# Gate/up pairs on one core: two matmuls that share a weight tile issued as one of 512 columns, in three of seven products

### What is the reference?

```python
D_MODEL = 1024; SEQ = 512; DEPTH = 1; D_FF = 2816

def hybrid_layer(x, w_in, ..., w_gate, w_up, w_down):
    hn = rms_norm(x, g_pre_mix)
    proj = hn @ w_in
    ...        # two kinds of attention and a short convolution, from slices of proj
    x = x + rms_norm(mixed @ w_out, g_post_mix)
    h2 = rms_norm(x, g_pre_ffn)
    ff = (jax.nn.silu(h2 @ w_gate) * (h2 @ w_up)) @ w_down
    return x + rms_norm(ff, g_post_ffn)
```

### Which lines change?

In the products P1 (form A11), P6 (S2) and P2 (A12), the matmuls hi·hi and hi·lo, which use the same weight tile `form_hi`, become one matmul: its moving operand is the `hi` strip and the `lo` strip of 256 columns each, now allocated in one tensor (`hn_hl`, `tok_hl`), and its result fills all 512 columns of a bank, the two terms side by side. The matmul lo·hi stays at 256 columns and adds to the left half. The halves must be added afterwards: P1 by ScalarE (copies the right half) and VectorE (new `sum_p1`), P6 by a second addition inside `sum_v6`, and the sum P1 + P2 by ScalarE's copy to `sp_c11` and VectorE's new `sum_c11`, from which SiLU reads. P2 waits for `p1_done` in place of `s1_done`. The product of SiLU and up (`product_of`) moves from the middle of VectorE's turn to behind `sum_c11`.

```diff
-        hn_hi = at("hn_hi", o, [P, KT, SEQ], F32R)
-        hn_lo = at("hn_lo", o + 16 * KB, [P, KT, SEQ], F32R)
+        hn_hl = at("hn_hl", o, [P, 2, KT, SEQ], F32R)
+        hn_hi, hn_lo = hn_hl[:, 0, :, :], hn_hl[:, 1, :, :]
+        sp_c11 = at("sp_c11", o + 17 * KB, [P, HALF])
...
-        tok_hi = at("tok_hi", o, [P, 4, HK, HALF], F32R)
+        tok_hl = at("tok_hl", o, [P, 2, 4, HK, HALF], F32R)
+        tok_hi, tok_lo = tok_hl[:, 0, :, :, :], tok_hl[:, 1, :, :, :]
         tok_f = at("tok_f", o + 16 * KB, [P, 4, HK, HALF])
-        tok_lo = at("tok_lo", o + 16 * KB, [P, 4, HK, HALF], F32R)
...
-                nc.scalar.copy(sp_s1[:, :], bank[:, SBANKS[par][0], 0:HALF]).then_inc(s1_done, 1)
+                nc.scalar.copy(sp_s1[:, :], bank[:, SBANKS[par][0], HALF:SEQ]).then_inc(s1_done, 1)
 
             def silu_first(q, par):
 
                 act_e.wait_ge(prod, q * 7 + (P2 + 1))
+                if not isinstance(q, int) or q >= 1:
+
+                    act_e.wait_ge(silu_done, q * 2 + (PLAIN - 1))
+                nc.scalar.copy(sp_c11[:, :], bank[:, SBANKS[par][0], HALF:SEQ]).then_inc(c11_kept, 1)
+                act_e.wait_ge(c11_done, q + 1)
                 act_e.wait_ge(act_done, q + 1)
-                nc.scalar.activation(silu_g[:, par, 0:HALF], bank[:, SBANKS[par][0], 0:HALF], ACT.Silu
-                                     ).then_inc(silu_done, 1)
+                nc.scalar.activation(silu_g[:, par, 0:HALF], sp_c11[:, :], ACT.Silu).then_inc(silu_done, 1)
...
+            def sum_p1(q, par):
+
+                dve.wait_ge(s1_done, q + 1)
+                nc.vector.tensor_tensor(sp_s1[:, :], bank[:, SBANKS[par][0], 0:HALF], sp_s1[:, :], ALU.add
+                                        ).then_inc(p1_done, 1)
+
+            def sum_c11(q, par):
+
+                dve.wait_ge(c11_kept, q + 1)
+                nc.vector.tensor_tensor(sp_c11[:, :], bank[:, SBANKS[par][0], 0:HALF], sp_c11[:, :], ALU.add
+                                        ).then_inc(c11_done, 1)
+
             def sum_v6(q, par):
 
-                dve.wait_ge(s1_done, q + 1)
+                dve.wait_ge(p1_done, q + 1)
                 dve.wait_ge(prod, q * 7 + (P6 + 1))
-                nc.vector.tensor_tensor(sp_v6[:, :], bank[:, SBANKS[par][1], 0:HALF], sp_s1[:, :], ALU.add
-                                        ).then_inc(post, 1)
+                wide = bank[:, SBANKS[par][1], :]
+                nc.vector.tensor_tensor(sp_s1[:, :], wide[:, 0:HALF], sp_s1[:, :], ALU.add).then_inc(v6_half, 1)
+                dve.wait_ge(v6_half, q + 1)
+                nc.vector.tensor_tensor(sp_v6[:, :], wide[:, HALF:SEQ], sp_s1[:, :], ALU.add).then_inc(post, 1)
...
                     fourth_sum(q + 1, 1 - par)
-                if before:
-                    product_of(q - 1, 1 - par)
+                sum_p1(q, par)
                 sum_v6(q, par)
...
+                sum_c11(q, par)
+                if before:
+                    product_of(q - 1, 1 - par)
                 up_first(q, par)
...
+            def wide_product(bank_no, par, form, mv, first):
+
+                for k in range(HK):
+                    mh, m_hl = mv(k)
+                    nc.tensor.matmul(bank[:, bank_no, :].rearrange("p (two n) -> p two n", two=2),
+                                     form_hi[par][:, form, k, :], m_hl, start=first and k == 0, stop=False,
+                                     skip_group_check=True)
+                    mm = nc.tensor.matmul(bank[:, bank_no, 0:HALF], form_lo[par][:, form, k, :], mh, start=False,
+                                          stop=k == HK - 1, skip_group_check=True)
+                mm.then_inc(prod, 1)
...
+            def direct_wide(k0, c0):
+                return lambda k: (hn_hi[:, k0 + k, c0:c0 + HALF], hn_hl[:, :, k0 + k, c0:c0 + HALF])
...
+            def tokens_wide(n):
+                return lambda k: (tok_hi[:, n, k, :], tok_hl[:, :, n, k, :])
...
                 if not first_pair:
-                    pe.wait_ge(silu_done, q * 2 + (PLAIN - 3))
+                    if not isinstance(q, int):
+                        pe.wait_ge(c11_done, q - 1)
...
-                block_product(a_bank, par, A11, direct(0, 0), True)
+                wide_product(a_bank, par, A11, direct_wide(0, 0), True)
...
-                block_product(b_bank, par, S2, tokens(T2), True)
+                wide_product(b_bank, par, S2, tokens_wide(T2), True)
...
-                pe.wait_ge(s1_done, q + 1)
-                block_product(a_bank, par, A12, direct(HK, 0), False)
+                pe.wait_ge(p1_done, q + 1)
+                wide_product(a_bank, par, A12, direct_wide(HK, 0), False)
...
```

More of the change, by code:

```diff
@@ L396, in hybrid_block @@
         s1_done = sem("s1_done")
+        p1_done = sem("p1_done")
+        c11_kept = sem("c11_kept")
+        c11_done = sem("c11_done")
+        v6_half = sem("v6_half")
         post = sem("post")
@@ L1830, in down_group @@
                 return mm
-            pe.wait_ge(silu_done, 2 * LAST_Q + PLAIN - 1)
+            pe.wait_ge(c11_done, LAST_Q)
             pe.wait_ge(post, 5 * LAST_Q)
@@ L1836, in _ @@
                 if n == 1:
-                    pe.wait_ge(silu_done, 2 * LAST_Q + PLAIN + 1)
+                    pe.wait_ge(c11_done, SP_PAIRS)
                     pe.wait_ge(post, 5 * SP_PAIRS)
```

### What did one profiled run look like?

The page is one execution under the profiler, slowest core; times in us unless marked ns, Lnnn a source line. Parts: engine busy times, 40 slices in busy tenths (PEclk is TensorE's granted clock), DMA queues, the critical chain, the costliest instruction groups (busy, mean ns, idle before and its releaser), DMA issues.

```text
span 583.5 us, 9854 instructions
## 1 busy us (share of the span) xinstructions
PE 573.6 (98%) x3517; PEld 511.9 (88%) x3517; DVE 459.5 (79%) x740; ACT 314.6 (54%) x520; POOL 127.5 (22%) x136
## 2 busy tenths in 40 slices
PE   7999999999999999999999999999999999999996
PEld 5878888888888878899999999999999998888884
DVE  4768888888768864779888887978798678888787
ACT  7636666566544544547353544445363465547752
POOL 1111011132200010063423223242423004344100
PEclk9999999999999999999999999999999999999999
DMA  7643433334123470302232313232231449999833
GB/s 296 179 151 111 120 94 108 125 92 127 55 74 120 137 285 36 109 37 72 77 141 77 140 72 144 72 110 106 102 113 72 144 151 286 261 215 205 163 144 144
DMA packets 27322, 76.82 MB, mean 132 GB/s; under 512 B 3194, under 2 KB 3194, under 8 KB 27292
## 3 DMA queue, kind: packets, MB, share of 16 engines
q1 hardware_dynamic: 18204, 54.83, 26.8%
q0 software_dynamic: 9088, 21.61, 16.9%
HBM read 69.06 MB, written 4.22 MB: 126 GB/s over the span
## 4 chain that ended last, share of the span: by engine, by line
PE 96%; DMA 1%; DVE 1%; ACT 1%; issue 0%; SPq 0%; DVEq 0%; ACTq 0%
PE bank L1765 12%; PE bank L1764 12%; PE bank L1763 12%; PE bank L1511 11%; PE bank L1513 11%; PE bank L1512 11%; PE bank L1817 6%; PE bank L1821 6%; PE bank L1819 6%; PE bank L1645 3%; PE bank L1633 2%; PE bank L1557 2%; PE bank L1623 1%; PE bank L1621 1%; DMA x_sb<-in_x 1%; PE bank L1604 1%
## 5 line engine op out<-in xcount | busy, mean ns | idle before, releaser
L1765 PE MATMUL bank<-tok_hi,form_lo 128*128 128x256 f32 x320 | 90.6, 283 | 0.0
L1764 PE MATMUL bank<-tok_lo,form_hi 128*128 128x256 f32 x320 | 90.6, 283 | 0.0
L1763 PE MATMUL bank<-tok_hi,form_hi 128*128 128x256 f32 x320 | 90.6, 283 | 0.0
L1511 PE MATMUL bank<-hn_hi,w_hi 128*128 128x512 f32 (+2 forms) x200 | 78.8, 394 | 0.1
L1513 PE MATMUL bank<-hn_hi,w_lo 128*128 128x512 f32 (+2 forms) x200 | 77.0, 385 | 0.0
L1512 PE MATMUL bank<-hn_lo,w_hi 128*128 128x512 f32 (+2 forms) x200 | 76.8, 384 | 0.0
L1765 PE MATMUL bank<-hn_hi,form_lo 128*128 128x256 f32 x240 | 67.9, 283 | 0.0
L1764 PE MATMUL bank<-hn_lo,form_hi 128*128 128x256 f32 x240 | 67.9, 283 | 0.0
L1763 PE MATMUL bank<-hn_hi,form_hi 128*128 128x256 f32 x240 | 67.9, 283 | 0.0
L1763 PEld LDWEIGHTS bank<-tok_hi,form_hi 128*128 128x128 f32 x320 | 61.4, 192 | 0.0
L1764 PEld LDWEIGHTS bank<-tok_lo,form_hi 128*128 128x128 f32 x320 | 61.4, 192 | 0.0
(11 more groups left out here) (199 smaller groups left out, 1394.2 us busy)
## 6 DMA issues: line engine op xcount, KB each, us to landing
raw<-in_w_in_units SPq DMA_DIRECT2D x24, 512.0 KB, 3.4
raw<-in_w_gate_units SPq DMA_DIRECT2D x22, 512.0 KB, 3.3
raw<-in_w_up_units SPq DMA_DIRECT2D x22, 512.0 KB, 4.2
down_x<-in_w_down POOLq DMA_DIRECT2D x15, 512.0 KB, 11.6
down_y<-in_w_down SPq DMA_DIRECT2D x10, 512.0 KB, 11.6
raw<-in_w_out SPq DMA_DIRECT2D x8, 512.0 KB, 3.3
q_lh<-q_hl POOLq DMA_DIRECT2D x12, 256.0 KB, 2.8
down_x<-in_w_down SPq DMA_DIRECT2D x5, 512.0 KB, 4.3
```

What stands on the lines that cost most here:

```text
L1511: nc.tensor.matmul(out_ap, sh, mh, start=first, stop=False)
L1763: nc.tensor.matmul(out_ap, sh, mh, start=first and k == 0, stop=False, skip_group_check=True)
L1764: nc.tensor.matmul(out_ap, sh, ml, start=False, stop=False, skip_group_check=True)
L1765: mm = nc.tensor.matmul(out_ap, sl, mh, start=False, stop=k == HK - 1, skip_group_check=True)
```

### How long did it take before?

| | before |
|---|---|
| median of three runs | 585.53 us (585.16 to 588.19) |
| the profiled execution's own time | 585.19 us |
| its span in the profile | 583.5 us |
| TensorE (PE) busy | 573.6 us, 98% of the span |
| VectorE (DVE) busy | 459.5 us, 79% |
| ScalarE (ACT) busy | 314.6 us, 54% |
| GpSimd (POOL) busy | 127.5 us, 22% |
| granted TensorE clock, mean | 0.998 of full speed |

### Did it help?

The edit cost 0.69% of the run time.

| | before | after |
|---|---|---|
| median | 585.70 us (6 runs) | 589.86 us (6 runs, 588.91 to 591.77) |
| ratio after to before | | 1.0069, 95% interval 1.0052 to 1.0087 |
| profiled execution, its span | 585.19 us, 583.5 us | 588.91 us, 587.2 us |
| TensorE (PE) busy | 573.6 us | 575.0 us |
| VectorE (DVE) busy | 459.5 us | 495.2 us |

The change made the kernel slower by 4.2 us. The profiled spans differ by 3.7 us, and the pair stage alone by 3.5 us.

What follows compares the result with a forecast made beforehand. The prediction took TensorE to bound the pair stage, with the added VectorE and ScalarE work fitting into gaps; 240 replacements saving 15.1 ns each give 3.6 us, so 581.8 us, range 580.7 to 583.9.

Steps and rivals of the forecast that it cites:

- The strongest way to the other side: Pair stage: VectorE's turn grows to some 10.3 us against 10.0, 20 pairs take 5 us longer, 590 us; slower: chance 0.05.
- The gain of a wide matmul: TensorE, pair stage: each 512-column matmul replacing two of 256 saves 15.1 ns, 240 of them 3.6 us.
- The cost of the additions: VectorE, pair stage: three more 128x256 additions, about 0.35 us apart, some 1.1 us a pair, fitting its idle time.
- The cost of the moved product: VectorE, behind sum_p1: ScalarE's copy, sum_c11 and the product fill the gap 339.68 to about 340.9; up addition slips a tenth.
- The room: VectorE, pair stage: idle times before the up and gate additions of 1.17 and 1.21 us would hold the added work.
- Where TensorE would wait: TensorE at P2: its new wait is met early, sum_p1 ending near 335.5, P2 starting about 2.5 us later; no waits expected.

### Why was the prediction wrong?

The forecast was 581.8 us, a gain of 3.6 us on 585.53 us (its own sum gives 581.9), with TensorE free of waits; measured were 589.86 us against 585.70. The strongest way to the other side that the prediction named, VectorE's turn (its series of operations for one pair) growing to some 10.3 us so that 590 us result, came true in its size: two turns last 20.58 us in the profile after the change, 10.29 us each, where a pair took 10.08 us before. Its reason did so only in part: the added exchanges alone fit into the turn, as the main cause shows.

**The main cause.** VectorE became the bound of the pair stage: it is busy for 49.17 of 50 us (41.13 before), and TensorE waits at the sixth product, P4, until `sum_v67` has read the bank, nine waits of 0.53 us, 4.8 us in all. Two parts of the change do this together. The added additions take the room, and operations stretched by GpSimd's weight sums overrun it. With GpSimd's sums cut to 8 of 128 columns (the other columns left out) and all else of the change in place, the pair stage fell from 205.1 to 200.3 us. With the product alone put back in its old place it took 203.2 us (587.92 us in all). With the product alone moved in the kernel before it stayed at 201.6 us (586.11 us in all, unchanged). So of the 4.8 us from 205.1 to 200.3, putting the product back recovers 1.9. The other 2.9 come with the meetings that are left then, of `form_lo` (1.17 us on average) and the first weight sum of a turn (1.06 us), both 0.68 us where the sums were cut. No run puts the product back and cuts the sums as well, so how the 2.9 us divide is not shown.

**The gain of a wide matmul: right in sign, mis-sized.** The forecast took 2 x 119.3 - 223.5 = 15.1 ns for each of 240 replacements, 3.6 us, with the 223.5 ns read in the down stage. Both figures divide a window by its count of records. Such a count takes in every record that overlaps the window, so it is a little too high: the 40 us window in the down stage counts 179 and holds 177 starts. By their starts, matmuls of 512 columns follow each other in the down stage after 0.2267 us (1.36 us for six):

```profile
539.80 0.39 PE L1817 MATMUL bank<-dw_hi,da_hi 128*128 128x512 f32 x1
...
540.48 0.39 PE L1817 MATMUL bank<-dw_hi,da_hi 128*128 128x512 f32 x1
...
541.16 0.39 PE L1817 MATMUL bank<-dw_hi,da_hi 128*128 128x512 f32 x1
```

Those of 256 columns follow after 0.1200 us (7.20 us for the sixty from 332.01 to 339.21, lines at the end of this section). That makes 13.3 ns and 3.2 us. In the pair stage a wide matmul and the narrow one behind it take 0.353 us, so the wide one takes about 0.235 us. Where TensorE was again the bound, with small sums on GpSimd, the pair stage was 200.3 us against 201.6, with one wait of 0.54 us left in the first pair: the matmuls themselves gain 1.8 us, about 7.6 ns each. Giving the moving operand in one run of 512 columns left 0.353 us; putting four wide matmuls behind one another gave 0.2325 us each, and 0.5 us over the stage. Neither two strips nor alternation explains most of the difference to the down stage; its cause stays open. The mis-sized gain makes the forecast 1.8 us too low; it does not turn a gain into a loss.

**The cost of the additions: somewhat too low.** The forecast was some 1.1 us a pair. The three additions from `sum_p1` on take 1.34 us where one took 0.33, and `sum_c11` another 0.33: 1.34 us added. Each passes its result to the next through a semaphore, and the steps are 0.54 and 0.46 us long instead of 0.33.

**The cost of the moved product: the step that failed.** The forecast had it fill VectorE's gap at its old duration, 0.68 us. In the new place it takes 1.45 us. GpSimd's two weight sums are released by an operation of VectorE's own turn, the third `form_lo`, so they run at the end of the turn in every pair. The product reads both operands from SBUF, as they do, and ends 0.55 us after the sum that was running when it started. The profile before had the warning, at the very place to which the product moved (VectorE, then GpSimd):

```profile
328.92 1.67 DVE L1300 TENSOR_TENSOR form_lo<-raw,form_hi 128x512 fp32r<-128x512 f32 x1
330.77 0.42 DVE L1359 TENSOR_TENSOR up_sb<-bank,sp_v 128x256 f32<-128x256 f32 x1 [0.18 <-PE bank L1765]
...
328.75 1.29 POOL L631 TENSOR_TENSOR sum_f<-raw 128x512 f32<-128x512 f32 x1 [6.83 <-DVE form_lo L1300]
330.00 1.74 POOL L632 TENSOR_TENSOR sum_f<-raw,raw 128x512 f32<-128x512 f32 x1
```

Every second `form_lo` of 512 columns took 1.67 us instead of 0.68. The Trainium skill, "SBUF — State Buffer", section "Who interferes with whom", says that a VectorE instruction with two SBUF inputs and a GpSimd instruction that reads SBUF contend, and that the ports they share are an exclusive lock. By that rule, putting the product beside GpSimd's sums lengthens it; the trace agrees, with 1.45 against 0.68 us.

**The room: read in one turn of two.** The forecast counted VectorE's idle times before the up and the gate addition as 1.17 and 1.21 us. The first is that long only in every second turn; in the others it is 0.18 us, as the line at 330.77 shows. On average a turn of the kernel before has 1.84 us of idle time (6.8 and 11.6 us in ten turns), not 2.38.

**Where TensorE would wait: the wrong wait was looked at.** The new wait of the fifth product, P2, for `sum_p1` is met early, as forecast: `sum_p1` ends at 337.45 in the profile after the change, and P2 starts at 338.14. But the old wait of P4 for `sum_v67` had only 1.60 us of room before. There the first matmul of a pair started at 332.01 and that of P4 at 339.21, and `sum_v67` ended at 337.61:

```profile
332.01 0.28 PE L1763 MATMUL bank<-hn_hi,form_hi 128*128 128x256 f32 x1
...
339.21 0.28 PE L1763 MATMUL bank<-tok_hi,form_hi 128*128 128x256 f32 x1
...
337.19 0.42 DVE L1346 TENSOR_TENSOR sp_v<-bank,sp_v 128x256 f32<-128x256 f32 x1
```

After the change `sum_v67` comes 5.55 us behind the start of VectorE's turn instead of 5.21 us: the additions put 1.0 us ahead of it, and the product's move took 0.6 us away. The larger part is the late start of the turn, 1.94 us behind the first matmul of the pair (332.44 to 334.38) instead of 0.39 us. The turn before it had ended late, with the stretched `form_lo` and product.

### What carries over to other kernels?

When work is added to an engine that runs in step with TensorE, follow every old wait behind it, not only the new ones, and compare the added time with the room of the whole turn. Before an operation is moved, look at what another engine does at the new place: an operation beside it that sometimes takes longer (here 1.67 us instead of 0.68) shows that the place is contended, and the moved one can pay too. Read the room from all turns and not from one. Take the price of a matmul from the stage it will run in, and from the distance between starts rather than from a count in a window; a small gain (here 15 ns a matmul forecast, some 7.6 measured) does not survive a spacing read elsewhere.

### What was not expected of the hardware?

- VectorE's product of 128x512, both operands in SBUF, took 0.68 us with GpSimd idle and 1.45 to 1.78 us when it started during a GpSimd sum; additions with one operand in PSUM stayed at 0.41 to 0.42 us.
- A float32r matmul of 512 columns was followed by the next after 0.2267 us in the down stage, 0.235 us between narrow ones in the pair stage and 0.2325 us in a row of its own kind there (0.2275 us in the stage's first product), all at a granted clock of 1.00.
- A wait of TensorE can cost time without standing in the list of waits: with the product put back, 0.13 to 0.17 us were lost at P4 in most pairs, and the list shows one wait of 0.3 us in the stage.
